# Contiguous halves of the first loads, and a down projection that runs two pairs behind at first

**Profiler page.** One profiled execution on the slowest core, in us unless ns is written; L12 is line 12 of the kernel. 1 busy time (PEld: TensorE's weight loads), 2 busy tenths in 40 slices (PEclk: granted clock), 3 DMA queues, 4 the chain that ended last, 5 costly groups with the idle time before them and its releaser, 6 DMA issues.

```text
span 349.7 us, 6309 instructions; the slowest of 8 cores (347.0 to 349.7 us)
## 1 busy us (share of the span) xinstructions
PE 341.5 (98%) x2546; PEld 323.9 (93%) x2546; DVE 177.4 (51%) x389; ACT 152.6 (44%) x279; POOL 88.6 (25%) x79
## 2 busy tenths in 40 slices
PE   6999999999999999999999999999999999999994
PEld 6999999999999987888888999999999999999992
DVE  1176889999733423444555541066444344334442
ACT  1155655103224824566645003386544445444534
POOL 3010551403332211200000212154434423443320
PEclk9999999999999999999999999999999999999999
DMA  7999999794443105944302999988999999991001
GB/s 142 314 332 315 342 323 311 209 269 134 122 120 122 60 2 142 340 144 165 112 0 48 245 321 336 358 274 255 300 308 315 324 316 319 321 318 42 2 1 60
DMA packets 20765, 74.16 MB, mean 212 GB/s; under 512 B 2304, under 2 KB 2560, under 8 KB 20352
## 3 DMA queue, kind: packets, MB, share of 16 engines
q1 hardware_dynamic: 20592, 73.50, 67.0%
q10 hardware_dynamic: 144, 0.26, 0.2%
HBM read 73.22 MB, written 0.52 MB: 211 GB/s over the span
## 4 chain that ended last, share of the span: by engine, by line
PE 95%; DMA 2%; ACT 1%; issue 0%; SPq 0%; DVE 0%; ACTq 0%
PE psum L1552 25%; PE psum L1309 18%; PE psum L1276 9%; PE psum L1277 8%; PE psum L1278 8%; PE psum L1526 4%; PE psum L1571 3%; PE psum L1577 3%; PE psum L1573 3%; PE psum L1357 2%; PE psum L1496 2%; PE psum L1453 2%; DMA raw<-weights 2%; PE psum L1436 1%; PE psum L1483 1%; PE psum L1294 1%
## 5 line engine op out<-in xcount | busy, mean ns | idle before, releaser
L1552 PEld LDWEIGHTS psum<-hn_normed,raw 128*128 128x128 f32 x672 | 78.7, 190 | 1.7
L1552 PE MATMUL psum<-hn_normed,raw 128*128 128x130 f32 x672 | 79.2, 275 | 0.0
L630 POOL TENSOR_TENSOR slab_lo<-raw,slab_hi 128x768 fp32r<-128x768 f32 x24 | 43.6, 1817 | 68.0 <-ACT slab_hi L914 68.0
L1309 PE MATMUL psum<-xg,raw 128*128 128x130 f32 (+2 forms) x368 | 47.6, 285 | 1.6 <-DMA raw<-weights 1.6
L1309 PEld LDWEIGHTS psum<-xg,raw 128*128 128x128 f32 x368 | 45.6, 195 | 2.0 <-DMA raw<-weights 1.9
L1238 DVE SCALAR_TENSOR_TENSOR acc<-psum,cols,acc 128x128 f32<-128x128 f32 x48 | 16.8, 351 | 47.5 <-ACT acc L945 47.5
L945 ACT ACTIVATE acc<-psum,cols 128x128 f32<-128x128 f32 x48 | 19.3, 452 | 30.4 <-PE psum L1552 30.2
L1276 PE MATMUL psum<-x_hi,wk_hi 128*128 128x256 f32 (+1 forms) x80 | 25.2, 314 | 0.0
L914 ACT ACTIVATE slab_hi<-raw 128x1024 fp32r<-128x1024 f32 x24 | 24.9, 1042 | 0.0
L1278 PE MATMUL psum<-x_hi,wk_lo 128*128 128x256 f32 (+1 forms) x80 | 24.3, 304 | 0.0
L1277 PE MATMUL psum<-x_lo,wk_hi 128*128 128x256 f32 (+1 forms) x80 | 24.3, 304 | 0.0
(11 more groups left out here) (202 smaller groups left out, 676.9 us busy)
## 6 DMA issues: line engine op xcount, KB each, us to landing
raw<-weights SPq DMA_DIRECT2D x114, 512.0 KB, 8.6
early_raw<-weights SPq DMA_DIRECT2D x13, 512.0 KB, 14.0
x_past<-x_past SPq DMA_DIRECT2D x2, 1024.0 KB, 15.4
raw<-weights SPq DMA_DIRECT2D x6, 256.0 KB, 7.4
x_past<-x_past SPq DMA_DIRECT2D x1, 1088.0 KB, 19.6
final_g<-final_norm SPq DMA_DIRECT2D x1, 512.0 KB, 6.9
x_past<-x_past SPq DMA_DIRECT2D x1, 384.0 KB, 9.4
own_block<-x_own SPq DMA_DIRECT2D x1, 324.0 KB, 3.2
```

Source lines behind the costliest of these rows:

```text
L630: e.tensor_tensor(slab_lo[j % SPLITS][:, part], raw_of(("down", j))[:, :, :].rearrange("p k n -> p (k n)")[:, part], slab_hi[j % SPLITS][: ...
L1309: last = e.matmul(psum[:, unit_bank(u), 0:TC - t0], w[:, k, :], xg[:, k, t0:TC], start=k == 0, stop=k == KC - 1)
L1552: last = e.matmul(psum[:, UP_BANKS[j % 3] + which, 0:T], w[:, k, :], normed[:, k, :], start=k == 0, stop=k == KC - 1)
```

**Starting point.**

| | before |
|---|---|
| median of 3 runs | 350.58 us (350.01 to 371.35) |
| profiled execution | 351.44 us; span of its slowest core 349.7 us, of the others 347.0 to 348.1 us |
| TensorE busy | 341.5 us, 98% of the span |
| VectorE, ScalarE, GpSimd busy | 177.4, 152.6 and 88.6 us |
| HBM read | 73.22 MB, 211 GB/s over the span |
| granted TensorE clock | 0.995 to 1.0 on all cores |

**Task.**

```python
def gated_conv_mlp(x, w_up, dw_w, dw_b, w_down):
    u = x @ w_up                       # 1024 -> 2 * 3072
    u = causal_dwconv(u, dw_w, dw_b)   # 3 taps
    gate, val = jnp.split(u, 2, axis=-1)
    return (jax.nn.gelu(gate) * val) @ w_down

for i in range(DEPTH):                 # DEPTH = 1
    hn = rms_norm(h, norm1[i])
    proj = hn @ w_in[i]                # conv, pool, q, k, v and three gates
    ...                                # conv module, pooling, attention
    mixed = g[:, :, 0] * y_a + g[:, :, 1] * y_b + g[:, :, 2] * y_c
    h = h + mixed @ w_o[i]
    h = h + gated_conv_mlp(rms_norm(h, norm2[i]), w_up[i], ffn_dw_w[i], ffn_dw_b[i], w_down[i])
return rms_norm(h, final_norm)[:, N_META:]
```

**Modification.** Three things are changed. In memory, each of the first three slabs and `x_own` is stored so that each half that is loaded is one contiguous block; sizes and order of these loads stay. In the MLP the down projection is two pairs behind up to pair 11, none is issued behind pair 12, and from pair 13 on it is three behind as before; the loads follow the order of use, so a down slab is loaded one pair earlier up to down slab 9. The products of ones stand in the first three pairs in place of four.

```diff
-RESTED = FFN_LAG + 1
+FIRST_LAG = 2
+LAG_GROWS_AT = 12
+RESTED = FIRST_LAG + 1
...
+def ffn_order(s):
+    order = []
+    for j in range(s.FC):
+        order.append(("up", j))
+        if j != LAG_GROWS_AT:
+            behind = j - (FIRST_LAG if j < LAG_GROWS_AT else FFN_LAG)
+            order += [("down", behind)] if behind >= 0 else []
+    return order + [("down", j) for j in range(s.FC - FFN_LAG, s.FC)]
...
-    for j in range(s.FC + FFN_LAG):
-        if j < s.FC:
-            order += [("up", j), ("up", s.FC + j)]
-        if j >= FFN_LAG:
-            order.append(("down", j - FFN_LAG))
+    for kind, j in ffn_order(s):
+        order += [("up", j), ("up", s.FC + j)] if kind == "up" else [("down", j)]
     return order
...
-    x_own_d = nc.dram_tensor("x_own", [P, KC + KC * TC], f32, kind="ExternalInput").ap()
+    x_own_d = nc.dram_tensor("x_own", [P, KC + KC // 2 * TC], f32, kind="ExternalInput").ap()
+    x_own_rest_d = nc.dram_tensor("x_own_rest", [P, KC // 2 * TC], f32, kind="ExternalInput").ap()
...
-            e.dma_start(own_block[:, 0:own_half], x_own_d[:, 0:own_half]).then_inc(x_own_in, 16)
+            def half_of(i, half):
+                return stream_d[i].rearrange("p n -> (p n)").rearrange("(a p n) -> a p n", a=2, p=P)[half]
+            e.dma_start(own_block[:, 0:own_half], x_own_d).then_inc(x_own_in, 16)
             for i in range(HALVED):
                 first_half = raw_of(STREAM[i])[:, 0:KC // 2, :].rearrange("p k n -> p (k n)")
-                e.dma_start(first_half, stream_d[i][:, 0:SLAB // 2]).then_inc(first_half_in[i], 16)
-            e.dma_start(own_block[:, own_half:], x_own_d[:, own_half:]).then_inc(x_own_rest_in, 16)
+                e.dma_start(first_half, half_of(i, 0)).then_inc(first_half_in[i], 16)
+            e.dma_start(own_block[:, own_half:], x_own_rest_d).then_inc(x_own_rest_in, 16)
...
-                    e.dma_start(rest, stream_d[i][:, SLAB // 2:SLAB]).then_inc(raw_in[slot_of[name]], 16)
+                    e.dma_start(rest, half_of(i, 1)).then_inc(raw_in[slot_of[name]], 16)
...
-            for j in range(FC + FFN_LAG):
-                if j < FC:
+            for kind, j in ffn_order(s):
+                if kind == "up":
                     up_proj(j)
-                if j == 0:
+                if kind == "down":
+                    down_proj(j)
+                if kind == "up" and j == 0:
                     ...
-                if j >= FFN_LAG:
-                    down_proj(j - FFN_LAG)
```

More of the change, by code:

```diff
@@ L1643 @@
             slabs.append(column_tile(w_in[0], first + i * P))
+    for i in range(HALVED):
+        halves = slabs[i].reshape(P, 2, -1).transpose(1, 0, 2)
+        slabs[i] = np.ascontiguousarray(halves).reshape(slabs[i].shape)
     weights = np.stack(slabs)
@@ L1667 @@
         past = np.concatenate([ordered[:, :, a:b].reshape(P, -1) for a, b in zip(bounds, bounds[1:])], axis=1)
-        own = np.concatenate([norm1_columns, window[:, :, s.OWN:].reshape(P, -1)], axis=1)
-        in_maps.append({"x_own": own, "x_past": np.ascontiguousarray(past),
+        own = window[:, :, s.OWN:].reshape(P, 2, -1)
+        in_maps.append({"x_own": np.concatenate([norm1_columns, own[:, 0]], axis=1),
+                        "x_own_rest": np.ascontiguousarray(own[:, 1]), "x_past": np.ascontiguousarray(past),
                         "weights": weights, "params": params, "inv_count": inv_count,
```

**Outcome.** The edit saved 0.51% of the run time.

The kernel takes 0.9949 of the time of before, with a 95% interval of 0.9931 to 0.9968: of 350.58 us that is 1.8 us less (1.1 to 2.4). Its median is 349.30 us. Some executions of every kernel here run at a lower granted clock and take up to 404.9 us, which the medians count (one further down is 360.15 us by them) and the ratios leave out: the ratio above rests on four executions of after (348.34 to 349.30 us) and five of before (350.01 to 351.27 us).

The account below looks back on a forecast made before the run. TensorE was taken to bound both places, its matmuls without a gap in the MLP and waiting 1.63 us at the start. 350.58 - 0.75 (MLP) - 0.4 (start) = 349.4 us, range 347.6 to 350.8 us.

Parts of the forecast that it names:

- The MLP term, 0.75 us: MLP, fourth pair: without its six products of ones it takes 3.50 us in place of 4.25, so 0.75 us goes.
- only moves a down projection of equal length: MLP, pair 12: the change there just shifts a down projection of the same length; no time was charged.
- No new wait for the first down projection: MLP: it can start at 235.04 us, its last operand, VectorE's part of slab_lo, is there at 234.38.
- That the down slabs move in the load order costs nothing: MLP loads: one down slab moves ahead of an up pair's slabs; TensorE has no DMA wait there, nothing charged.
- The start, estimated at 0.4 us: Start of the kernel: contiguous halves may land the first half slab sooner; gain estimated at 0.4 us, at most 2.9.
- let the first half slab land sooner: Start: if contiguous halves bring it earlier, at most TensorE's 1.63 us of waiting for it can go.
- The bound of 2.9 us: Start: most that can go, 1.63 us of waiting plus part of 1.25 us of slower first eight matmuls.
- closing the gap would keep the first eight products at full speed: Start: without the wait they might keep their speed from the products of ones, 1.25 us in place of 2.50.
- the rows show no cost of the strided reading: Start loads: the profile rows show no cost of strided reading itself; the reason given for estimating only 0.4 us.
- The way to the other side, a lower granted clock in the MLP: MLP: clock falls to 1.2 GHz for two pairs, kernel ends near 360 us; slower by over 2%: 0.02.

**Why the prediction was right, and which of its sizes were not.**

**The main cause.** Most of the 1.8 us come from the start, by the storage of the first three slabs: with their halves contiguous and all else as before the kernel took 0.9964 of the time (0.9948 to 0.9981), 1.3 us. When each half is 2 KB out of rows of 4096 bytes, the two cores of each pair (0 and 1, 2 and 3, ...) share the memory unevenly: from 2 to 10 us after the start one moves 203 to 231 GB/s and the other 250 to 283, and the slow core waits for its halves (0.54 and 0.20 us on core 2 of before, nothing on core 3) and reaches its first product of keys, the first work behind the start, about 1 us later (29.0 us against 27.8 us on cores 2 and 3 of before). With only these halves made contiguous all cores move 249 to 257 GB/s and reach it at 27.3 to 28.1 us. As the time is that of the slowest of eight cores and TensorE has no slack behind the start (from that product to the end 319.0 to 319.3 us on every core of before), the late core sets the end. That the storage costs 1.3 us is shown. How much of it is the uneven split is not: a pair also moves more together with contiguous halves (499 to 509 GB/s against 466 to 488 with the loads of before). The rest comes from six products of ones: with them alone removed, 0.9975 (0.9959 to 0.9992), and 0.6 us in the trace.

The Trainium skill says in "HBM Reference", section "Specifications (TRN2)", that the two cores of a domain share its bandwidth. The trace agrees as far as it goes: the two cores of a pair move 463 to 500 GB/s together with the strided halves, however they split it.

**The time and the side.** Forecast were 349.4 us and a gain of 1.15 us; the median is 349.30 us, and the ratio 0.9949 is a gain of 1.8 us. Both terms have the right sign and the right place. That the two times agree within 0.1 us is luck: the MLP was put 0.15 us too high and the start 0.9 us too low, and the median of after is the highest of the four executions that the ratio counts, of which the others took 348.34 to 348.57 us.

**The MLP term, 0.75 us: right mechanism, slightly too large.** It was the difference between pair 3 with products of ones (4.25 us) and a pair without them (3.50 us). Pair 3 did fall from 4.25 to 3.49 us, but the whole stretch from the first transpose ahead of the MLP to the down projections at its end fell by 0.6 us only (120.9 to 120.3 us), on every core. A seam accounts for about half of what is missing: two pairs in a row with nothing between them take 0.08 us more than two pairs apart (7.08 us for pairs 12 and 13 against twice 3.50). The prediction said that pair 12 "only moves a down projection of equal length", and missed that. The other half is not explained.

**No new wait for the first down projection: right.** The down projection now starts one pair earlier, at 233.55 us, and its last operand is ready 0.66 us ahead of it, as much as the two rows of before had given (234.38 and 235.04).

**That the down slabs move in the load order costs nothing: right.** No DMA wait stands in TensorE's timeline from 219 to 260 us on any core of after.

**The start, estimated at 0.4 us: right place and side, but other waits than it named, and three times too small.** The prediction let the first half slab land sooner. The bound of 2.9 us was read from core 0 alone, which waited 1.63 us for its first half slab and ran its first products at half their speed. Between the two profiled executions that core gained just 2.9 us (first product of keys from 30.6 to 27.7 us), but that is no proof of the bound: the wait belongs to that one execution of before. In three other kernels with the same loads of the slabs the first product on a slab starts at 5.0 to 5.7 us on every core (7.37 us there) and no core reaches the keys later than 29.4 us. With only the slabs' halves made contiguous it starts at 5.0 to 5.6 us, hardly sooner. What goes are the waits for later loads: with the loads of before and only the six products of ones removed the slow core of each pair waited two or three times, 0.8 to 1.6 us in all, and with contiguous halves no core waited more than once, 0.68 us at most. The thought that closing the gap would keep the first eight products at full speed isn't borne out either: core 1 of before waited 1.64 us and they took 1.35 us, core 3 didn't wait and they took 2.00 us, and on core 0 of after they took 1.86 us without a wait. And the estimate beneath the bound rested on the sentence that the rows show no cost of the strided reading. They were rows of one core. What those of the other cores show is a difference between the two cores of a pair, in the trace of before as 204 against 274 GB/s. The measured share is 1.3 us (0.7 to 1.8), by the run with only the halves of the slabs made contiguous.

**The way to the other side, a lower granted clock in the MLP: it didn't come.** In the profiled execution of after the granted clock was 1.00, the 2.4 GHz level, on all cores from 219 to 340 us. Even in the kernel with only the six products of ones removed, which runs four f32 pairs in a row and the fourth without such products, it stayed at 1.00 and that pair took 3.50 us. "TensorE: Matmul & The Clock Gate" of the Trainium skill, section "Part 1: The HAM clock gate", says that a clock gate sets the rate by how busy the array has been. The trace agrees here: TensorE was busy 12.00 of the 12.00 us ahead of that pair, and the clock stayed high.

**What the reordering is worth: nothing that can be seen.** Removing the products of ones without it gave the same 0.6 us in the same stretch.

**What stays open.** A row pitch of 4352 bytes ended the uneven sharing (239 to 245 GB/s on all cores) but gave 349.71 and 349.80 us, against a median of 350.07 us of before beside it. That points to a part of its own for contiguity, but two executions don't show it, and how much belongs to each isn't settled. A pitch of 8192 bytes parts the cores too, no more than 4096 does (217 to 232 against 252 to 266 GB/s). Why the first half slab came late on cores 0 and 1 of before isn't known. Why the memory shares unevenly at these pitches is not shown by any run.

**What to carry to other kernels.**

When the time is that of the slowest core, read the start on all cores and not on one: a cost can be a difference between cores that share a memory. Store what the first loads fetch as contiguous blocks; halves of rows with a pitch of 4096 bytes cost 1.3 us here at equal bytes and equal sizes. And test each part of a bundled change by itself: of the four here, the layout of the slabs brought most of the gain, one constant (`RESTED`, the number of pairs with products of ones) the rest, and the reordering and the layout of `x_own` (the core's own tokens) nothing that could be measured.

**What the runs showed of the hardware that was not expected.**

- Two cores of a pair that read 2 KB out of every 4096 bytes at once don't get equal shares: 203 to 216 against 250 to 283 GB/s in the twelve pairs of three kernels with the loads of before (204 to 231 against 259 to 269 in a fourth). Which core of the pair wins changes from run to run (core 3 in the kernel before, core 2 with the MLP alone changed).
- 256 bytes more of pitch (4352) made the shares even, at 481 to 489 GB/s for a pair; contiguous halves brought 498 to 520 GB/s in the two kernels with only the layout changed, while in the kernel after one pair of cores had only 466. "DMA: Bandwidth & Descriptors" of the Trainium skill, section "Latency and other measured facts", tells of HBM row pitches at large powers of two, 512 KiB and more, that lower the rate, and of padding by 4 KiB that restores it where 192 bytes don't. The pitches here are far smaller, 256 bytes are enough to even the split, and what they change is above all how the rate is split.
- Two f32 pairs in a row take 0.08 us more at their seam than with a product of ones or a down projection between them (7.08 against twice 3.50 us).
